# Jobs of 64 places of an expert layer: the fold by matmul becomes plain transposes, and ScalarE and VectorE add the two halves

## The chip, the cores and the metric

One core of a Trainium2 chip runs the whole program. The metric is the device time of one execution in microseconds (us), the median of several. TensorE (PE), VectorE (DVE), ScalarE (ACT) and GpSimd (POOL) each run their own instruction list in order and wait for one another by semaphores; SyncE (SP) issues the loads of the weights.

## What is computed

A decoder of two layers on 256 tokens of width 1024 in float32: an mLSTM mixer with a dense SwiGLU, then an attention mixer with a mixture of experts, top 2 of 8. The change is in the mixture of experts. Its reference, cut:

```python
def moe_swiglu(h, w_router, w_gu, w_down):
    def fn(t):
        logits = (t @ w_router).astype(jnp.float32)
        top_v, top_i = lax.top_k(logits, TOP_K)
        ...
        gu = jnp.einsum('nd,edf->nef', t, w_gu)
        act = jax.nn.silu(gu[..., :FFN_EXPERT]) * gu[..., FFN_EXPERT:] * gate[..., None].astype(t.dtype)
        return jnp.einsum('nef,efd->nd', act, w_down)
```

With FFN_EXPERT = 3584 each expert has 11 million gate, up and down weights, 44 MB in float32; all eight are read.

## The kernel before

**Slots.** The weights come in slots of 1 MB (128 x 2048 float32), numbered through the program. For each slot SP issues one load into `raw` (a ring of 7), ScalarE copies it, rounded, into `w_hi` (a ring of 4, L740), VectorE subtracts the two into `w_lo`, which lies over `raw` (L1338), and TensorE multiplies with both parts. `s_used` counts the slots that TensorE has finished: the load of slot n waits for slot n-7, ScalarE's copy of slot n for slot n-4. `s_hi` and `s_lo` count copies and subtractions.

**Jobs.** A job is one expert with the tokens gathered for it: 28 up slots (gate and up weights) and 14 down slots. The four larger experts are jobs of 128 places (kind 0): activations are split in hi and lo parts, three products a piece (`mm3`), 12 matmuls of 512 columns a slot. The four smaller are jobs of 64 places (kind 1): the hi part of the 64 tokens stands in columns 0 to 63 and the lo part in columns 64 to 127 of one stationary operand (`both`, `at_b`), so that two products a piece do, 8 matmuls a slot. The output then has 128 rows: row t is the sum of the high part of token t, row t+64 that of its low part, and the two have to be added.

**Phases.** The up slots of one job run with the down slots of the job before it, in the order up, up, down, with m = 0 to 13 and (c, h) = divmod(m, 2): h = 0 computes 512 gate columns into bank 0, h = 1 the 512 up columns into bank 1. Jobs of 128 and 64 places alternate. After a first phase that has up slots of a 128-job alone there are seven mixed phases, and at the end 14 down slots alone. Four of the seven have `up == 1`: the 64-phases, 42 slots each; the three others are the 128-phases. In three of the 64-phases the tokens of the next job are gathered too (`gather`, banks 7, `rows_g`, `ht_hi`, `ht_lo`).

**The 64-phase, for each c.** ScalarE copies bank 0 to `sg` (L785) and bank 1 to `av` (L793). `folded(c)` on TensorE multiplies each of their 8 blocks of 128 columns with `fold`, a 128 x 64 matrix of two identities one over the other: this transposes and adds the two halves at once, and the gate and the up part share one bank (L1992). `silu_b(c)` on ScalarE takes Silu from the bank into `sgt` (L752); `product_b(c)` on VectorE multiplies it with the up part in the bank into `avt` (L1358); `high_b(c)` on ScalarE rounds it into `at_b` (L756), and `low_b(c)` on VectorE writes the rest beside it (L1365). `at_b` is what the down slots of the following phase multiply with.

**Order.** It is written by hand. Each engine's phase calls `split(m)`, which splits slots until slot m of the phase is done, and puts the small work between; AHEAD = 3, TURN = 4, and `last` is the second up slot of m. The lines of the calls for h = 0, c > 0 of a 64-phase in the kernel before:

```python
# ScalarE
split(last + AHEAD)
used(last)
...
a(sg[:, c % 2, :], B[0][:, :], ACT.Copy).then_inc(s_bg, 1)
if c:
    high_b(c - 1, 0)
# VectorE
split(last + 2)
product_b(c - 1, 0)
split(last + AHEAD)
```

Of the kernel before, what the change touches and what calls it, by code (L numbers as in the profile page):

```python
# [20 lines left out]
P = 128  # L21
# [16 lines left out]
CAP_B = 64  # L38
# [5 lines left out]
TURN = 4  # L44
# [13 lines left out]
def trunk(nc, x, packed, wts, moe, norm_ffn1, norm_final, out):  # L58
# [114 lines left out]
    def sem(name):  # L173
        return ctx.enter_context(nc.semaphore(name))
# [42 lines left out]
    s_gah, s_gal = sem("gathered_hi"), sem("gathered_lo")  # L217
    s_gc, s_gates = sem("place_gates_copied"), sem("token_gates_ready")
    s_bg, s_bu, s_bt = sem("b_gate_copied"), sem("b_up_copied"), sem("b_folded")
    s_bsilu, s_bact, s_bhi, s_blo = sem("b_silu_done"), sem("b_act_done"), sem("b_at_hi_ready"), sem("b_at_lo_ready")  # L220
    s_yh, s_yl, s_scat, s_fin = sem("y_hi_ready"), sem("y_lo_ready"), sem("scattered"), sem("final_ready")


# [38 lines left out]

    def down_slot(d, paired):
        return 3 * d + 2 if paired else d

    block = ctx.enter_context(nc.Block())

# [149 lines left out]
    def _(act):  # L417
# [310 lines left out]
        def phase(i, first, up, up_plus, down, gather, gather_job):  # L728


            paired = up is not None and down is not None
            length = (UP_SLOTS if up is not None else 0) + (DOWN_SLOTS if down is not None else 0)
            nxt = [TURN]

            def split(m):
                while nxt[0] <= m and (up is not None or nxt[0] < length):
                    n = first + nxt[0]
                    act.wait_ge(landed[n % RAW], i * (16 * 2 * JOB_SLOTS // RAW) + 16 * (n // RAW + 1))
                    act.wait_ge(s_used, i * (2 * JOB_SLOTS) + (n - SPLIT + 1))
                    a(w_hi[:, n % SPLIT, :], raw[:, n % RAW, :], ACT.Copy).then_inc(s_hi, 1)  # L740
                    nxt[0] += 1

            def used(m):
                act.wait_ge(s_used, i * (2 * JOB_SLOTS) + (first + m + 1))

            def high_a(c, plus):
                act.wait_ge(s_tp, (i + plus) * 7 + (11 + c + 1))
                a(at_hi[:, 4 * c * P:(4 * c + 4) * P], B[4 + c % 2][:, :], ACT.Copy).then_inc(s_tph, 1)

            def silu_b(c, plus):  # L750
                act.wait_ge(s_bt, (i + plus) * 7 + (c + 1))
                a(sgt[:, c % 2, :], B[4 + c % 2][:, 0:4 * CAP_B], ACT.Silu).then_inc(s_bsilu, 1)  # L752

            def high_b(c, plus):
                act.wait_ge(s_bact, (i + plus) * 7 + (c + 1))
                a(at_b[:, 4 * c * P:(4 * c + 4) * P].rearrange("p (k t) -> p k t", k=4)[:, :, 0:CAP_B],  # L756
                  avt[:, c % 2, :].rearrange("p (k t) -> p k t", k=4), ACT.Copy).then_inc(s_bhi, 1)

            for m in range(DOWN_SLOTS):
                c, h = divmod(m, 2)  # L760
                if up is None:
                    split(down_slot(m, paired) + AHEAD)
                    if m == 0:
                        high_b(6, 0)
                    continue
                last = up_slot(c, h, 1, paired)
                if up == 0 and h == 0:
                    split(last + AHEAD)
                    used(last)
                    act.wait_ge(s_mul, (i + up_plus) * 7 + (12 + c))  # L770
                    a(sg[:, 0, :], B[0][:, :], ACT.Silu).then_inc(s_silu, 1)
                    if c:
                        high_a(c - 1, up_plus)
                elif up == 0:
                    split(last + AHEAD)
                    if c == 0 and down == 1:
                        high_b(6, 0)
                elif h == 0:
                    split(last + AHEAD)
                    used(last)  # L780
                    if c == 0:
                        act.wait_ge(s_mul, i * 7 + (12 + 7))
                    if c >= 2:
                        act.wait_ge(s_bt, i * 7 + (c - 1))
# [3 lines that stand above are left out]
                    else:  # L788
                        high_a(6, 0)
                else:  # L790
                    split(last + AHEAD)
                    used(last)
                    a(av[:, c % 2, :], B[1][:, :], ACT.Copy).then_inc(s_bu, 1)  # L793
                    if gather is not None and m == gather + 4:
                        gathered_rows(1, B[7], gather_job * 2)
                    if c < 6:
                        split(last + AHEAD + 2)
                        silu_b(c, 0)
                if m == 3 and down is not None:
                    places_copied(i * 2 + (down + 1), up)  # L800
                if gather is not None:
                    if m == gather + 3 or (m == gather + 4 and up == 0):
                        gathered_rows(m - gather - 3, B[7], gather_job * 2)
                    if m in (gather + 5, gather + 7):
                        gathered_high((m - gather - 5) // 2, B[7], gather_job * 2, 1 - up)
            split(length - 1 + AHEAD)
            if down is not None:
                act.wait_ge(s_gc, i * 2 + (down + 1))
                for h in range(2):
                    if h == 0:  # L810
                        act.wait_ge(s_y, i * 2 + (9 + down + 1))
                    else:
                        used(length - 1)
                    a(y_hi[:, h * 512:(h + 1) * 512], B[2 + h][:, :], ACT.Copy, scale=gcol[:, down:down + 1]).then_inc(s_yh, 1)
            if up == 1:
                silu_b(6, 0)
            split(length - 1 + TURN)

        phase(0, N0, 0, 0, None, 3, 1)
        act.wait_ge(s_tab, 1)  # L820
# [15 lines left out]
    def _(dve):  # L836
# [492 lines left out]
        def phase(i, first, up, up_plus, down, gather, gather_job):  # L1329
# [17 lines left out]
            def product_a(c):  # L1347
# [2 lines left out]
                dve.wait_ge(s_tp, (i + up_plus) * 7 + (11 + c))  # L1350
                v.tensor_tensor(av[:, 0, :], sg[:, 0, :], B[1][:, :], ALU.mult).then_inc(s_mul, 1)

            def product_b(c, plus):
                dve.wait_ge(s_bsilu, (i + plus) * 7 + (c + 1))
                if c >= 2:
                    dve.wait_ge(s_bhi, (i + plus) * 7 + (c - 1))
                    dve.wait_ge(s_blo, (i + plus) * 7 + (c - 1))
                v.tensor_tensor(avt[:, c % 2, :], sgt[:, c % 2, :], B[4 + c % 2][:, 4 * CAP_B:8 * CAP_B],  # L1358
                                ALU.mult).then_inc(s_bact, 1)

            def low_b(c, plus):
                dve.wait_ge(s_bact, (i + plus) * 7 + (c + 1))
# [13 lines left out]
            for m in range(DOWN_SLOTS):  # L1376
# [16 lines left out]
                elif h == 0:  # L1393
                    if c:
                        split(last + 2)
                        product_b(c - 1, 0)
                    split(last + AHEAD)
                    if c == 0:
                        low_a(6, 0)
                else:  # L1400
# [15 lines left out]
            if down is not None:  # L1416
                dve.wait_ge(s_gc, i * 2 + (down + 1))
                for h in range(2):
                    dve.wait_ge(s_yh, i * 4 + (2 * down + h + 1))
                    v.scalar_tensor_tensor(y_lo[:, h * 512:(h + 1) * 512], B[2 + h][:, :], gcol[:, down:down + 1],  # L1420
                                           y_hi[:, h * 512:(h + 1) * 512].bitcast(F32), ALU.mult, ALU.subtract).then_inc(s_yl, 1)
                if up == 1:
                    product_b(6, 0)
                    split(length - 1 + TURN)
                for n, bank in enumerate((6, 7, 1, 5)):
                    t, half = divmod(n, 2)
                    dve.wait_ge(s_scat, i * 8 + (4 * down + n + 1))
                    dve.wait_ge(s_xu, i * 8 + (4 * down + 9 + n))
# [27 lines left out]
    def _(pe):  # L1456
# [511 lines left out]
        def phase(i, first, up, up_plus, down, gather_at, gather_job, following):  # L1968
# [10 lines left out]
                    ins = nc.tensor.transpose(B[4 + c % 2][:, j * P:(j + 1) * P], av[:, 0, j * P:(j + 1) * P], ident[:])  # L1979
                ins.then_inc(s_tp, 1)  # L1980

            def folded(c):
                pe.wait_ge(s_bg, i * 7 + (c + 1))
                pe.wait_ge(s_bu, i * 7 + (c + 1))
                if c >= 2:
                    pe.wait_ge(s_bact, i * 7 + (c - 1))
                else:
                    pe.wait_ge(s_tpl, i * 7 + (11 + 7))
                for half, src in enumerate((sg, av)):
                    for j in range(4):  # L1990
                        to = (4 * half + j) * CAP_B
                        ins = mm(B[4 + c % 2][:, to:to + CAP_B], src[:, c % 2, j * P:(j + 1) * P], fold[:],  # L1992
                                 start=True, stop=True)
                ins.then_inc(s_bt, 1)

            for m in range(DOWN_SLOTS):
                c, h = divmod(m, 2)
                if up is not None:
                    if m == 1 and down is not None:
                        pe.wait_ge(s_xu, i * 8 + (4 * down + 11))  # L2000
                    if m == 2 and down is not None:
                        pe.wait_ge(s_xu, i * 8 + (4 * down + 12))
                    if c and up == 0:
# [10 lines left out]
                if down is not None:  # L2014
                    down_part(i, first + down_slot(m, paired), m, down)
                if h == 1 and up == 1:
                    folded(c)
                if m == 2 and paired:
                    places(i * 2 + (down + 1))
                if gather_at is not None:  # L2020
# [22 lines left out]
                pe.wait_ge(s_mul, (i + up_plus) * 7 + (12 + 7))  # L2043
                pe.wait_ge(s_tpl, (i + up_plus) * 7 + (11 + 6))
            else:
                pe.wait_ge(s_bact, i * 7 + 6)
            if up is None:
                pe.wait_ge(s_xu, i * 8 + 16)
            if paired:
                pe.wait_ge(s_sgc, i * 2 + (down + 2))  # L2050
            for n, b in enumerate((6, 7, 1, 5)):
                t, half = divmod(n, 2)
                pe.wait_ge(s_yl, i * 4 + (2 * down + half + 1))
                sel = selt[:, down, t * P:(t + 1) * P]
                mm(B[b][:, :], sel, y_hi[:, half * 512:(half + 1) * 512], start=True, stop=False)
# [93 lines left out]
```

## Time and profile before

| | |
|---|---|
| median of 3 runs | 1441.38 us (1440.57 to 1446.83) |
| the profiled execution | 1444.14 us, its span 1442.4 us, mean granted clock 0.986 |
| instructions in the span | 19065 |
| read from HBM | 429 MB |
| mixed phases | 622.04 to 1389.36 us of the span, by VectorE's subtractions |

The span is the time from the first to the last instruction of the profile. Busy times are of one engine; two instructions that overlap in an engine's pipeline count once. TensorE's ends are modelled, so that 100% busy means that the next matmul always started before the modelled end of the one before. "PEld" is the load of the stationary operand, "<-" in brackets names what ended an idle time.

### The profile page before, as it was taken

The page shows a single profiled execution, that of the slowest core. Times are in us where ns is not written, and L with a number is a line of the kernel's source. Part 1 is how long each engine was busy: PE and PEld are TensorE (multiplying, and loading weights), DVE is VectorE, ACT ScalarE, POOL GpSimd, SP SyncE. Part 2 cuts the span into 40 slices and gives each one's busy share as a digit, 9 for nine tenths or more (in the row PEclk, how much of TensorE's full clock was granted, in tenths as well). Part 3 has the DMA queues.
Part 4 walks back from the last instruction along what each step waited for, and adds up shares of the span by engine and source line. Part 5 has one row for each costly group of instructions (what it writes and reads, how often), then busy time and mean ns, then how long its engine had stood idle before and what let it go on. Part 6 is the DMA issues. An engine that isn't in the chain of part 4 may idle for free.

```text
span 1442.4 us, 19065 instructions
## 1 busy us (share of the span) xinstructions
PE 1397.5 (97%) x6994; PEld 1149.6 (80%) x6994; DVE 1183.8 (82%) x1090; ACT 1022.2 (71%) x1065; POOL 42.3 (3%) x97
## 2 busy tenths in 40 slices
PE   7999999999999989999999999999999999999997
PEld 6987888888985468788888878888878888878874
DVE  6855645537757769899999999999999999999987
ACT  5546544435547847688888888887888887887875
POOL 7000000001000010000000000000000000000000
PEclk9999999999999989999999999999999999999999
DMA  7443555554620037899999999999999999999985
GB/s 306 166 159 126 191 179 200 175 181 156 247 90 29 1 132 289 325 379 421 406 407 398 395 386 408 403 412 398 393 398 395 409 415 395 391 413 384 422 353 237
DMA packets 59708, 431.69 MB, mean 299 GB/s; under 512 B 6624, under 2 KB 6624, under 8 KB 7520
## 3 DMA queue, kind: packets, MB, share of 16 engines
q1 hardware_dynamic: 59472, 429.95, 76.3%
q8 instruction: 57, 0.93, 0.3%
q10 hardware_dynamic: 144, 0.52, 0.1%
q14 instruction: 35, 0.29, 0.1%
HBM read 429.40 MB, written 1.05 MB: 298 GB/s over the span
## 4 chain that ended last, share of the span: by engine, by line
PE 89%; DVE 4%; DMA 3%; ACT 2%; issue 2%; POOL 0%; DVEq 0%; POOLq 0%; ACTq 0%; SPq 0%
PE bank L1461 19%; PE bank L1463 19%; PE bank L1462 19%; PE bank L1930 6%; PE bank L1931 6%; PE bank L1949 3%; PE bank L1992 3%; PE bank L1950 3%; DMA raw<-in_moe 2%; PE bank L1806 2%; PE bank L1832 2%; DVE w_lo L1338 2%; PE bank L1901 1%; PE bank L1816 1%; PE bank L1979 1%
## 5 line engine op out<-in xcount | busy, mean ns | idle before, releaser
L1338 DVE TENSOR_TENSOR w_lo<-raw,w_hi 128x2048 fp32r<-128x2048 f32 x332 | 748.8, 2286 | 44.3 <-ACT w_hi L740 41.7
L740 ACT ACTIVATE w_hi<-raw 128x2048 fp32r<-128x2048 f32 x332 | 632.4, 1919 | 133.1 <-PE bank L1463 59.3
L1461 PE MATMUL bank<-w_hi,ht_hi 128*128 128x512 f32 (+1 forms) x768 | 300.0, 391 | 0.9 <-DVE ht_lo L877 0.9
L1463 PE MATMUL bank<-w_hi,ht_lo 128*128 128x512 f32 (+1 forms) x768 | 296.7, 386 | 0.0
L1462 PE MATMUL bank<-w_lo,ht_hi 128*128 128x512 f32 (+1 forms) x768 | 296.4, 386 | 0.0
L845 DVE TENSOR_TENSOR w_lo<-raw,w_hi 128x2048 fp32r<-128x2048 f32 x74 | 168.8, 2288 | 110.2 <-ACT w_hi L428 110.2
L428 ACT ACTIVATE w_hi<-raw 128x2048 fp32r<-128x2048 f32 x74 | 141.3, 1918 | 93.3 <-PE bank L1463 93.0
L1930 PE MATMUL bank<-w_hi,ht_hi 128*128 128x512 f32 x448 | 177.4, 396 | 1.4 <-DVE w_lo L1338 1.4
L1931 PE MATMUL bank<-w_lo,ht_hi 128*128 128x512 f32 x448 | 174.8, 390 | 0.0
L1461 PEld LDWEIGHTS bank<-w_hi,ht_hi 128*128 128x128 f32 x768 | 144.8, 189 | 29.8 <-issue 1.4
L1463 PEld LDWEIGHTS bank<-w_hi,ht_lo 128*128 128x128 f32 x768 | 144.7, 188 | 29.5
L1462 PEld LDWEIGHTS bank<-w_lo,ht_hi 128*128 128x128 f32 x768 | 144.9, 189 | 28.2
L1461 PE MATMUL bank<-w_hi,at_hi 128*128 128x512 f32 x312 | 122.6, 393 | 2.2 <-DVE w_lo L1338 2.1
L1463 PE MATMUL bank<-w_hi,at_lo 128*128 128x512 f32 x312 | 121.5, 390 | 0.0
L1462 PE MATMUL bank<-w_lo,at_hi 128*128 128x512 f32 x312 | 121.4, 389 | 0.0
L1930 PEld LDWEIGHTS bank<-w_hi,ht_hi 128*128 128x128 f32 x448 | 84.2, 188 | 19.9 <-DVE w_lo L1338 2.7
L1931 PEld LDWEIGHTS bank<-w_lo,ht_hi 128*128 128x128 f32 x448 | 84.2, 188 | 17.0
L1949 PE MATMUL bank<-w_hi,at_b 128*128 128x512 f32 x224 | 91.5, 408 | 1.2 <-DVE w_lo L1338 1.0
L1950 PE MATMUL bank<-w_lo,at_b 128*128 128x512 f32 x224 | 88.8, 397 | 0.0
L1461 PEld LDWEIGHTS bank<-w_hi,at_hi 128*128 128x128 f32 x312 | 58.6, 188 | 16.6 <-DVE w_lo L1338 4.9
L1463 PEld LDWEIGHTS bank<-w_hi,at_lo 128*128 128x128 f32 x312 | 58.6, 188 | 12.4
L1462 PEld LDWEIGHTS bank<-w_lo,at_hi 128*128 128x128 f32 x312 | 58.6, 188 | 11.8
(325 smaller groups left out, 1679.7 us busy)
## 6 DMA issues: line engine op xcount, KB each, us to landing
raw<-in_moe SPq DMA_DIRECT2D x336, 1024.0 KB, 7.6
raw<-in_wts SPq DMA_DIRECT2D x71, 1024.0 KB, 4.9
xs<-in_x SPq DMA_DIRECT2D x2, 512.0 KB, 4.0
out<-xn SPq DMA_DIRECT2D x2, 512.0 KB, 2.6
pk<-in_packed SPq DMA_DIRECT2D x1, 517.0 KB, 5.9
g1b<-in_norm_ffn ACTq DMA_DIRECT2D x1, 512.0 KB, 4.5
gfb<-in_norm_final SPq DMA_DIRECT2D x1, 512.0 KB, 10.0
```

What stands on the lines that cost most here:

```text
L428: a(w_hi[:, n % SPLIT, :], raw[:, n % RAW, :], ACT.Copy).then_inc(s_hi, 1)
L740: a(w_hi[:, n % SPLIT, :], raw[:, n % RAW, :], ACT.Copy).then_inc(s_hi, 1)
L845: v.tensor_tensor(w_lo[:, n % RAW, :], raw[:, n % RAW, :], w_hi[:, n % SPLIT, :].bitcast(F32), ALU.subtract).then_inc(s_lo, 1)
L1338: v.tensor_tensor(w_lo[:, n % RAW, :], raw[:, n % RAW, :], w_hi[:, n % SPLIT, :].bitcast(F32), ALU.subtract).then_inc(s_lo, 1)
L1461: mm(out_, sh, mh, start=first, stop=False)
L1462: mm(out_, sh, ml, start=False, stop=False)
L1463: return mm(out_, sl, mh, start=False, stop=last)
L1930: mm(bank[:, :], both, weights(w_hi, n, 512)[:, k, :], start=kk == 0, stop=False)
L1931: ins = mm(bank[:, :], both, weights(w_lo, n, 512)[:, k, :], start=False, stop=kk == 7)
L1949: mm(B[2 + half][:, :], at_b[:, block], weights(w_hi, n, 1024)[:, k, w], start=first, stop=False)
L1950: ins = mm(B[2 + half][:, :], at_b[:, block], weights(w_lo, n, 1024)[:, k, w], start=False, stop=last)
L1992: ins = mm(B[4 + c % 2][:, to:to + CAP_B], src[:, c % 2, j * P:(j + 1) * P], fold[:], start=True, stop=True)
```

## The change

In a 64-phase the 8 fold products of each c become 8 transposes of full 128 x 128 blocks (`turned_b`), the gate part into bank 4, the up part into bank 5 (bank 1 for the last c). `high_parts(c)` on ScalarE copies the high halves of both banks into `sgt` and `avt`; `sums_b(c)` on VectorE adds the low halves from the banks; `silu_b` then works in SBUF in place, and `product_b` has both operands in SBUF. The calls move: `high_parts(c)` stands where `silu_b(c)` stood, `silu_b(c-1)` after the next split on ScalarE; `sums_b(c-1)` stands where `product_b(c-1)` stood on VectorE, and `product_b(c-1)` after the next split. TensorE's wait for bank 4 is now `s_bsum` of c-1. The four scatter products of a 128-job's down part use banks 6, 7, 5, 1 instead of 6, 7, 1, 5.

The diff, cut to its core:

```diff
+
+    def b_banks(c):
+
+        return B[4], B[1 if c == 6 else 5]
+
+    def scatter_banks(down):
+
+        return (6, 7, 5, 1) if down == 0 else (6, 7, 1, 5)
...
+            def high_parts(c):
+
+                act.wait_ge(s_bt, i * 7 + (c + 1))
+                if c >= 2:
+                    act.wait_ge(s_bact, i * 7 + (c - 1))
+                    act.wait_ge(s_blo, i * 7 + (c - 1))
+                for bank, dst in zip(b_banks(c), (sgt, avt)):
+                    a(dst[:, c % 2, :].rearrange("p (k t) -> p k t", k=4),
+                      bank[:, :].rearrange("p (k o t) -> p k o t", k=4, o=2)[:, :, 0, :], ACT.Copy).then_inc(s_bcopy, 1)
+
             def silu_b(c, plus):
-                act.wait_ge(s_bt, (i + plus) * 7 + (c + 1))
-                a(sgt[:, c % 2, :], B[4 + c % 2][:, 0:4 * CAP_B], ACT.Silu).then_inc(s_bsilu, 1)
+                act.wait_ge(s_bsum, (i + plus) * 14 + (2 * c + 1))
+                a(sgt[:, c % 2, :], sgt[:, c % 2, :], ACT.Silu).then_inc(s_bsilu, 1)
...
                 elif h == 0:
                     split(last + AHEAD)
+                    if c:
+                        silu_b(c - 1, 0)
                     used(last)
...
                     if c < 6:
                         split(last + AHEAD + 2)
-                        silu_b(c, 0)
+                        high_parts(c)
...
             if up == 1:
+                high_parts(6)
+            split(length - 1 + TURN)
+            if up == 1:
                 silu_b(6, 0)
-            split(length - 1 + TURN)
...
+            def sums_b(c, plus):
+
+                for n, (bank, dst) in enumerate(zip(b_banks(c), (sgt, avt))):
+                    dve.wait_ge(s_bcopy, (i + plus) * 14 + (2 * c + n + 1))
+                    sums = dst[:, c % 2, :].rearrange("p (k t) -> p k t", k=4)
+                    v.tensor_tensor(sums, sums, bank[:, :].rearrange("p (k o t) -> p k o t", k=4, o=2)[:, :, 1, :],
+                                    ALU.add).then_inc(s_bsum, 1)
+
             def product_b(c, plus):
                 dve.wait_ge(s_bsilu, (i + plus) * 7 + (c + 1))
-                if c >= 2:
-                    dve.wait_ge(s_bhi, (i + plus) * 7 + (c - 1))
-                    dve.wait_ge(s_blo, (i + plus) * 7 + (c - 1))
-                v.tensor_tensor(avt[:, c % 2, :], sgt[:, c % 2, :], B[4 + c % 2][:, 4 * CAP_B:8 * CAP_B],
-                                ALU.mult).then_inc(s_bact, 1)
+                dve.wait_ge(s_bsum, (i + plus) * 14 + (2 * c + 2))
+                v.tensor_tensor(avt[:, c % 2, :], sgt[:, c % 2, :], avt[:, c % 2, :], ALU.mult).then_inc(s_bact, 1)
...
                 elif h == 0:
                     if c:
                         split(last + 2)
+                        sums_b(c - 1, 0)
+                    split(last + AHEAD)
+                    if c:
                         product_b(c - 1, 0)
-                    split(last + AHEAD)
...
                 if up == 1:
+                    sums_b(6, 0)
+                    split(length - 1 + TURN)
                     product_b(6, 0)
                     split(length - 1 + TURN)
-                for n, bank in enumerate((6, 7, 1, 5)):
+                for n, bank in enumerate(scatter_banks(down)):
                     t, half = divmod(n, 2)
...
-            def folded(c):
+            def turned_b(c):
+
                 pe.wait_ge(s_bg, i * 7 + (c + 1))
                 pe.wait_ge(s_bu, i * 7 + (c + 1))
-                if c >= 2:
-                    pe.wait_ge(s_bact, i * 7 + (c - 1))
+                if c:
+                    pe.wait_ge(s_bsum, i * 14 + 2 * c)
                 else:
                     pe.wait_ge(s_tpl, i * 7 + (11 + 7))
-                for half, src in enumerate((sg, av)):
+                for bank, src in zip(b_banks(c), (sg, av)):
                     for j in range(4):
-                        to = (4 * half + j) * CAP_B
-                        ins = mm(B[4 + c % 2][:, to:to + CAP_B], src[:, c % 2, j * P:(j + 1) * P], fold[:],
-                                 start=True, stop=True)
+                        ins = nc.tensor.transpose(bank[:, j * P:(j + 1) * P], src[:, c % 2, j * P:(j + 1) * P], ident[:])
                 ins.then_inc(s_bt, 1)
...
                 if down is not None:
                     down_part(i, first + down_slot(m, paired), m, down)
                 if h == 1 and up == 1:
-                    folded(c)
+                    turned_b(c)
...
             else:
-                pe.wait_ge(s_bact, i * 7 + 6)
+                pe.wait_ge(s_bsum, i * 14 + 12)
             if up is None:
                 pe.wait_ge(s_xu, i * 8 + 16)
             if paired:
                 pe.wait_ge(s_sgc, i * 2 + (down + 2))
-            for n, b in enumerate((6, 7, 1, 5)):
+            for n, b in enumerate(scatter_banks(down)):
                 t, half = divmod(n, 2)
+                if up == 1 and n == 3:
+                    pe.wait_ge(s_bsum, i * 14 + 14)
                 pe.wait_ge(s_yl, i * 4 + (2 * down + half + 1))
                 sel = selt[:, down, t * P:(t + 1) * P]
                 mm(B[b][:, :], sel, y_hi[:, half * 512:(half + 1) * 512], start=True, stop=False)
```

ScalarE's list in the first 64-phase, from the copy of `av` for c = 0 on. `w_hi` is a slot's rounding copy; before:

```order
L793 ACTIVATE av<-bank 128x512
L740 ACTIVATE w_hi<-raw 128x2048 x2
L752 ACTIVATE sgt<-bank 128x256
L740 ACTIVATE w_hi<-raw 128x2048
L785 ACTIVATE sg<-bank 128x512
L756 ACTIVATE at_b<-avt 128x4x64
L740 ACTIVATE w_hi<-raw 128x2048 x3
```

The same place of the changed kernel:

```order
L813 ACTIVATE av<-bank 128x512
L748 ACTIVATE w_hi<-raw 128x2048 x2
L765 ACTIVATE sgt<-bank 128x256
L765 ACTIVATE avt<-bank 128x256
L748 ACTIVATE w_hi<-raw 128x2048
L770 ACTIVATE sgt<-sgt 128x256
L805 ACTIVATE sg<-bank 128x512
L774 ACTIVATE at_b<-avt 128x4x64
L748 ACTIVATE w_hi<-raw 128x2048 x3
```

Silu went from ahead of the single `w_hi` to behind it, two copies took its old place, and the copy into `at_b` stands where it stood, with three `w_hi` behind it.

VectorE's list at the same c (`w_lo` is a slot's subtraction); before:

```order
L1338 TENSOR_TENSOR w_lo<-raw,w_hi 128x2048 x5
L1358 TENSOR_TENSOR avt<-sgt,bank 128x256
L1338 TENSOR_TENSOR w_lo<-raw,w_hi 128x2048 x2
L1365 TENSOR_TENSOR at_b<-avt,at_b 128x4x64
L1338 TENSOR_TENSOR w_lo<-raw,w_hi 128x2048 x2
```

The same place of the changed kernel:

```order
L1360 TENSOR_TENSOR w_lo<-raw,w_hi 128x2048 x5
L1380 TENSOR_TENSOR sgt<-sgt,bank 128x256
L1380 TENSOR_TENSOR avt<-avt,bank 128x256
L1360 TENSOR_TENSOR w_lo<-raw,w_hi 128x2048
L1386 TENSOR_TENSOR avt<-sgt,avt 128x256
L1360 TENSOR_TENSOR w_lo<-raw,w_hi 128x2048
L1392 TENSOR_TENSOR at_b<-avt,at_b 128x4x64
L1360 TENSOR_TENSOR w_lo<-raw,w_hi 128x2048 x2
```

Two additions stand where the product stood, and the product into `avt` has moved behind one more `w_lo`: one `w_lo` follows it before `at_b`'s lower part, where two did. The `w_lo` behind the product is that of the slot whose `w_hi` is the first of the three behind `at_b` in ScalarE's list.

## Rows read from the trace of the kernel before

**Rows 1.** The page's head and its parts 1 and 2.

```profile
span 1442.4 us, 19065 instructions
PE 1397.5 (97%) x6994; PEld 1149.6 (80%) x6994; DVE 1183.8 (82%) x1090; ACT 1022.2 (71%) x1065; POOL 42.3 (3%) x97
...
PEclk9999999999999989999999999999999999999999
```

**Rows 2.** Stretches: length, PE, PEld, DVE, ACT, POOL busy, PE clock, DMA share, GB/s.

```profile
622.04:728.97 106.93, 106.93 (x532) 90.33 (x532) 101.51 (x61) 92.68 (x76) 0.00 (x0) 1.00 1.01 408
728.97:840.59 111.62, 111.62 (x517) 92.11 (x516) 106.23 (x67) 90.16 (x66) 0.00 (x0) 1.00 0.99 400
840.59:949.65 109.06, 107.19 (x527) 89.40 (x526) 104.32 (x66) 92.80 (x76) 0.00 (x0) 1.00 1.00 400
949.65:1060.78 111.13, 111.13 (x515) 91.70 (x514) 106.14 (x67) 89.94 (x67) 0.00 (x0) 1.00 1.00 399
1060.78:1169.80 109.02, 107.89 (x530) 89.84 (x529) 104.46 (x67) 92.96 (x76) 0.00 (x0) 1.00 1.00 403
1169.80:1281.04 111.24, 111.24 (x514) 91.56 (x513) 106.16 (x66) 89.98 (x67) 0.00 (x0) 1.00 0.99 399
1281.04:1389.36 108.32, 106.87 (x515) 87.12 (x514) 103.22 (x63) 91.22 (x72) 0.00 (x0) 1.00 1.00 407
```

**Rows 3.** The chain that ended last, 622 to 700 us, pieces: start us, us, what.

```profile
632.26 0.44 PE bank L1979 x4
641.81 1.73 PE bank L1992 x16
```

**Rows 4.** Waits, 622 to 1390 us: us in total, times, longest.

```profile
ACT w_hi L740 <- DMA raw<-in_moe: 45.5, 80, 1.8
ACT w_hi L740 <- PE bank L1463: 43.4, 56, 1.6
DVE w_lo L1338 <- ACT w_hi L740: 32.2, 68, 1.6
```

**Rows 5.** Groups by line and shape: busy, mean ns of one, idle before.

```profile
L709 ACT ACTIVATE rows_g<-bank 128x512 f32<-128x512 f32 x16 | 9.5, 593 | 2.9 <-PE bank L1901 2.9
L714 ACT ACTIVATE ht_hi<-bank 128x512 fp32r<-128x512 f32 x8 | 4.7, 592 | 0.3 <-PE bank L1915 0.3
L1315 DVE TENSOR_TENSOR ht_lo<-bank,ht_hi 128x512 fp32r<-128x512 f32 x8 | 5.5, 685 | 1.2 <-ACT ht_hi L714 1.1
L1320 DVE TENSOR_TENSOR ht_hi<-bank,ht_hi 128x256 fp32r<-128x256 f32 x8 | 3.3, 414 | 0.0
L752 ACT ACTIVATE sgt<-bank 128x256 f32<-128x256 f32 x28 | 10.3, 367 | 0.0
L1979 PE MATMUL bank<-ident,av 128*128 128x128 f32 x112 | 16.8, 272 | 0.0
```

**Rows 6.** VectorE in order of time, from 1341 us: start us, us.

```profile
1351.91 2.29 DVE L1338 TENSOR_TENSOR w_lo<-raw,w_hi 128x2048 fp32r<-128x2048 f32 x1 [0.27 <-ACT w_hi L740]
1354.12 0.41 DVE L1358 TENSOR_TENSOR avt<-sgt,bank 128x256 f32<-128x256 f32 x1
1354.45 2.29 DVE L1338 TENSOR_TENSOR w_lo<-raw,w_hi 128x2048 fp32r<-128x2048 f32 x1
1356.99 2.29 DVE L1338 TENSOR_TENSOR w_lo<-raw,w_hi 128x2048 fp32r<-128x2048 f32 x1 [0.25 <-ACT w_hi L740]
```

**Rows 7.** ScalarE in order of time, the same stretch.

```profile
1352.45 1.92 ACT L740 ACTIVATE w_hi<-raw 128x2048 fp32r<-128x2048 f32 x1 [0.30 <-DMA raw<-in_moe]
1354.27 0.57 ACT L785 ACTIVATE sg<-bank 128x512 f32<-128x512 f32 x1
1354.75 0.41 ACT L756 ACTIVATE at_b<-avt 128x256 fp32r<-128x256 f32 x1
1355.05 1.91 ACT L740 ACTIVATE w_hi<-raw 128x2048 fp32r<-128x2048 f32 x1
```

**Rows 8.** VectorE, ScalarE and TensorE in order of time, around 1397 us.

```profile
1397.61 0.41 DVE L1358 TENSOR_TENSOR avt<-sgt,bank 128x256 f32<-128x256 f32 x1
1398.05 0.42 ACT L756 ACTIVATE at_b<-avt 128x256 fp32r<-128x256 f32 x1 [0.78 <-DVE avt L1358]
1397.08 0.80 PE L2055 MATMUL bank<-y_hi,selt 128*128 128x512 f32 x1 [2.89 <-DVE y_lo L1420]
1400.66 0.63 PE L1949 MATMUL bank<-w_hi,at_b 128*128 128x512 f32 x1
1401.09 0.63 PE L1950 MATMUL bank<-w_lo,at_b 128*128 128x512 f32 x1
1406.32 0.39 PE L1949 MATMUL bank<-w_hi,at_b 128*128 128x512 f32 x1
1406.55 0.39 PE L1950 MATMUL bank<-w_lo,at_b 128*128 128x512 f32 x1
```

**Rows 9.** Busy time by stretch around that gap, columns as in group 2.

```profile
1396.00:1400.00 4.00, 2.92 (x7) 2.32 (x8) 4.00 (x5) 1.69 (x2) 0.00 (x0) 0.50 0.86 354
1404.00:1408.00 4.00, 4.00 (x19) 3.21 (x18) 2.34 (x2) 4.00 (x3) 0.00 (x0) 1.00 0.76 266
1412.00:1416.00 4.00, 4.00 (x19) 3.13 (x18) 4.00 (x3) 3.44 (x2) 0.00 (x0) 1.00 1.01 424
```

More of the change, by code:

```diff
@@ L219, in trunk @@
     s_bg, s_bu, s_bt = sem("b_gate_copied"), sem("b_up_copied"), sem("b_folded")
-    s_bsilu, s_bact, s_bhi, s_blo = sem("b_silu_done"), sem("b_act_done"), sem("b_at_hi_ready"), sem("b_at_lo_ready")
+    s_bcopy, s_bsum, s_bsilu, s_bact, s_bhi, s_blo = sem("b_high_copied"), sem("b_summed"), sem("b_silu_done"), sem("b_act_done"), sem("b_at_hi_ready"), sem("b_at_lo_ready")
     s_yh, s_yl, s_scat, s_fin = sem("y_hi_ready"), sem("y_lo_ready"), sem("scattered"), sem("final_ready")
@@ L1999, in phase @@
                     if m == 1 and down is not None:
-                        pe.wait_ge(s_xu, i * 8 + (4 * down + 11))
+                        pe.wait_ge(s_xu, i * 8 + (4 * down + (12 if down else 11)))
                     if m == 2 and down is not None:
```

## The prediction

> **What bounds the kernel now.** I read the head of the page first: TensorE is busy for 97% of the span, at full granted clock nearly throughout [rows 1]. That alone would say that work taken off TensorE is time gained. The busy time by stretch says more. In the four 64-phases the VectorE column holds 101.5, 104.3, 104.5 and 103.2 us of 106.9, 109.1, 109.0 and 108.3, and TensorE's column is 107 to 108 there [rows 2]. So VectorE has 5.4, 4.7, 4.6 and 5.1 us free in a 64-phase, 19.8 us in the four together. The loads are the third candidate: they move 400 to 408 GB/s in these phases [rows 2], and the best short stretch has 424 [rows 9]. A phase of 42 slots is 44.0 MB, so at 424 GB/s it can't take less than 103.9 us. Three resources stand within 5% of each other. The waits agree: VectorE waits for ScalarE's `w_hi` 68 times, 32.2 us over all mixed phases, ScalarE waits for loads 45.5 us and for TensorE to free a slot about as long [rows 4]. Nobody waits long for anybody. In such a kernel what counts is where the next engine's free time is spent.
>
> **What is removed.** A fold of 16 passes takes 1.73 us of the chain, four transposes of the same block size take 0.44 us [rows 3]. Eight transposes are then 0.88 us, so TensorE gives back 0.85 us per c, and with 4 phases of 7 c that is 28 x 0.85 = 24 us. This is paid out only where TensorE is the last to be ready.
> The rows also show each of these transposes with a duration of 272 ns [rows 5]; the four overlap, which is why four cost 0.44 us and not 1.09. The Trainium skill ("TensorE: Matmul & The Clock Gate", Part 4: PE-mode transpose) gives about 275 ns for a transpose in a kernel's context. Read as the spacing, 8 transposes would be 2.2 us, 0.47 us more than the fold, and the edit would cost 28 x 0.47 = 13 us instead of saving 24; the chain's 0.44 us for four speaks for the shorter value, which I take.
>
> **What is added on ScalarE.** Two copies of 128 x 256 per c out of a bank, 0.37 us each by the nearest row (the old Silu from a bank; the copy of 512 columns is 0.59) [rows 5]. ScalarE has 13 to 17 us free in each 64-phase [rows 2], and 7 x 2 x 0.37 = 5.2 us fit. Silu's new place reads SBUF; no row shows a Silu there, the copy into `at_b` out of SBUF takes 0.41 [rows 7], so between 0.37 and 0.5, hidden as well. Cover gone, all of this would be at most 28 x 0.9 = 25 us.
>
> **What is added on VectorE.** Two additions of 128 x 256 per c. The row that is like them, a strided bank operand of that size, has 0.414 us [rows 5], and an operation of this size delays its successor by 0.33 us (1354.12 to 1354.45) [rows 6]. Bounds 0.33 and 0.41; I take 0.33. 28 x 2 x 0.33 = 18.5 us. The product in SBUF stays at 0.41. By itself this would just fit into the 19.8 us that VectorE has free.
>
> **The move, and the wait that it makes.** Here lies the forecast. Take m = 2c. Before, VectorE's product for c-1 came ahead of the `w_lo` of slot last+3. ScalarE's copy into `at_b`, which waits for that product, stands ahead of the `w_hi` of slot last+4. So VectorE had one whole `w_lo` (2.29 us) to do while ScalarE did `at_b` and that `w_hi`. In rows: the product at 1354.12, `w_lo` at 1354.45, meanwhile `at_b` at 1354.75 and `w_hi` at 1355.05, which ends at 1356.96, and the next `w_lo` starts at 1356.99 after 0.25 us of waiting [rows 6, 7]. Only once did ScalarE wait for the product [rows 8].
> In the changed order the product stands behind the `w_lo` of last+3, and the next thing on VectorE's list is the `w_lo` of last+4. That one needs the `w_hi` of last+4, which stands on ScalarE's list behind `at_b`, which waits for the product. Whatever the other engines do, VectorE must therefore stand idle from the end of the product until `at_b` and a whole `w_hi` are done:
> - product's end to `at_b`'s start: 1397.61 + 0.41 = 1398.02 to 1398.05, 0.03 us [rows 8];
> - `at_b` to the next `w_hi`: 1354.75 to 1355.05, 0.30 us [rows 7];
> - `w_hi`: 1.92 us [rows 7]; its end to the `w_lo`: 0.03 us.
>
> Sum 2.28 us. It occurs at m = 2, 4, ... 12 in each 64-phase, 24 times (the product of c = 6, at the end of the phase, is followed by other work): 24 x 2.28 = 54.7 us. In three of the phases ScalarE has more work between `at_b` and that `w_hi`: once `rows_g` and twice `ht_hi`, about 0.49 us each net of overlap (0.59 alone [rows 5]), 9 x 0.49 = 4.4; behind `ht_hi`, VectorE has `ht_lo` to do (0.65 net of 0.685 [rows 5]), which fills part of six of the gaps: 6 x 0.65 = 3.9. Net +0.5. So 55 us of forced idle time in place of the 19.8 us of loose idle time. Of the latter, most ends when VectorE is the last one, as slots are then loaded and freed ahead of it: I keep 2 us in all (bounds 0 and 13).
>
> **The sum.** VectorE's busy time in the four phases is 413.5 us [rows 2]. 413.5 + 18.5 + 55.2 + 2 = 489 us against the 433.3 us that the phases take now: +56 us. A check for one c: six `w_lo` of 2.25 (2.21 and 2.29 in the rows [rows 6]), `low_b` 0.33, two sums 0.66, product 0.41, idle 2.28 make 17.2 us per six slots. The loads need 6.29 MB / 424 GB/s = 14.8 us and TensorE 56 matmuls of 0.23 us [rows 8] and 0.88, 13.8 us. VectorE is the bound by more than 2 us.
> Part comes back in the three 128-phases. There TensorE is the bound (111.6 of 111.6 us) and VectorE is free for 5.4, 5.0 and 5.1 us [rows 2]; VectorE arrives late there and can regain its lead over TensorE, at most those 5 us, and I take half, 2.5 each: -7.5 us. After the last 64-phase nothing comes back.
> TensorE now idles 17.2 - 13.8 = 3.4 us per six slots, mostly in one piece, before the late slot. A gap of 2.89 us is followed by a granted clock of 0.50 (1.2 of 2.4 GHz) and matmuls 0.43 us apart instead of 0.23 [rows 8, 9]. Work at half clock for some 6 us costs TensorE about 3 us, which the gap of 3.4 us just holds; it can make a slot late for the `w_hi` that waits for it. I add 3 us in all (bounds 0 and 12).
> The scatter banks and TensorE's new waits (for sums made six slots earlier) are free: cover for them is a whole period of 17 us.
> 56 - 7.5 + 3 = 51.5 us. The profiled execution took 1444.1 us, its span is 1442.4, the median is 1441.4; I add to the median: **1493 us**.
>
> **The rivals.**
> - *No net change.* The gap is filled after all, or hidden by TensorE's lead, so that only the sums count: 18.5 us on VectorE against 19.8 us free, 0 to +7 us, about 1444. For it: VectorE's lead of a slot or so over TensorE exists at each phase's start. Against it: the lead is used up once, and the gap comes every six slots. Chance 0.07.
> - *Faster.* TensorE is the bound everywhere, as its 97% suggests, and the forced gap isn't there: -24 us, 1417 us. Its point of decision: VectorE must still finish a 64-phase in under the 107 to 108 us of TensorE's column, and it would need 104 + 4.6 already without any gap. The loads' 103.9 us allow at most 5 us per phase, 1421. Chance 0.04.
> - *TensorE is the bound and transposes are dear*: 28 x (8 x 0.272 - 1.73) = +12.5 us by the durations in the rows, 1454 us. Chance 0.02. The figure of the Trainium skill's page named above would give about the same, +13.
> - *The clock.* The gaps bring the half clock in most periods and TensorE joins VectorE on the path. At half clock for half of the time TensorE needs 13.8 x 1.5 = 20.7 us for six slots, 3.5 more than VectorE; over 24 periods that is +84 us on top at the worst, and 25 us on top if it occurs in a third: 1518 us. Against it: the slower TensorE is, the shorter its gap. Chance 0.08.
>
> **How the numbers follow.** Forecast 0.79, the others 0.07, 0.04, 0.02, 0.08. The forecast's own range is 1475 to 1512: up by 7.5 for no lead regained, 11 for idle time that stays elsewhere and down by the same 7.5 and by up to 10 for gaps that start late, not all at once; taking in a part of the clock's case and of smaller gaps the range is 1470 to 1520. 0.5% is 7 us here, about what a measurement can tell from no change. Faster by over 0.5%: 0.05; within 0.5%: 0.07; slower: 0.88.
>
> **What would show it.** In the changed profile each product into `avt` should be followed on VectorE by an idle time of about 2.3 us that ends with ScalarE's `w_hi`, 24 times; ScalarE's `at_b` should show waits for the product; the 64-phases should take 118 to 124 us, the 128-phases 108 to 111; the loads should fall to about 360 GB/s in the 64-phases; the chain should hold VectorE and ScalarE; eight transposes should take 0.9 us. The forecast is wrong if the `w_lo` after the product starts within 1 us, or if TensorE stays without gaps in the 64-phases.

## The result

The changed kernel takes 1494.41 us (median of 4, 1488.65 to 1495.01), the kernel before 1443.39 (median of 4): a ratio of 1.0346, 95% interval 1.0325 to 1.0368. It is 51 us slower; forecast were 1493 us and +51.5.

The profiled execution is the shortest of the four, 1488.65 us with a span of 1486.9. Its page, the head and parts 1 and 4:

```profile
span 1486.9 us, 18816 instructions
PE 1386.8 (93%) x6770; PEld 1124.9 (76%) x6770; DVE 1198.6 (81%) x1146; ACT 1035.7 (70%) x1121; POOL 42.1 (3%) x97
...
PE 65%; DVE 17%; issue 11%; ACT 5%; DMA 1%; DVEq 0%; POOL 0%; ACTq 0%; POOLq 0%; SPq 0%
```

The same line of part 4 before:

```profile
PE 89%; DVE 4%; DMA 3%; ACT 2%; issue 2%; POOL 0%; DVEq 0%; POOLq 0%; ACTq 0%; SPq 0%
```

TensorE's busy time fell by 11 us against [rows 1], VectorE's rose by 15, and VectorE's share of the chain went from 4% to 17%. The same seven phases as in [rows 2], with the same columns (length; PE, PEld, DVE, ACT, POOL busy; granted clock, DMA share, GB/s); the first, third, fifth and seventh are the 64-phases:

```profile
617.87:738.00 120.13, 105.99 (x486) 85.52 (x486) 104.96 (x73) 96.23 (x89) 0.00 (x0) 0.99 0.97 378
738.00:848.82 110.82, 110.09 (x504) 90.30 (x504) 106.53 (x70) 89.57 (x69) 0.00 (x0) 1.00 0.97 384
848.82:970.69 121.87, 106.49 (x483) 85.00 (x482) 107.82 (x80) 96.56 (x89) 0.00 (x0) 0.99 0.96 372
970.69:1081.52 110.83, 110.08 (x504) 90.29 (x504) 106.52 (x70) 89.46 (x69) 0.00 (x0) 1.00 0.98 386
1081.52:1203.49 121.97, 106.74 (x483) 84.85 (x482) 107.90 (x80) 96.56 (x89) 0.00 (x0) 0.99 0.97 376
1203.49:1314.93 111.44, 111.44 (x504) 91.58 (x504) 106.57 (x70) 89.82 (x68) 0.00 (x0) 0.98 0.97 381
1314.93:1435.02 120.09, 106.94 (x467) 84.76 (x466) 106.09 (x76) 94.84 (x85) 0.00 (x0) 0.96 0.95 376
```

The 64-phases add up to 484.1 us against 433.3, +50.8. The three 128-phases are 333.1 against 334.0. In the 64-phases VectorE is busy for 426.8 us (413.5 before) and idle for 57.3 (19.8 before): of the 50.8 us, 13.3 are work and 37.5 are idle time. The phases of this execution begin 4.2 us earlier than in the trace before (617.87 against 622.04), ahead of any changed instruction, which is why its span is only 44.5 us longer.

One c of the last 64-phase. VectorE in order of time (start us, us, and in brackets the idle time before and its releaser):

```profile
1393.04 0.42 DVE L1380 TENSOR_TENSOR sgt<-sgt,bank 128x256 f32<-128x256 f32 x1
1393.37 0.42 DVE L1380 TENSOR_TENSOR avt<-avt,bank 128x256 f32<-128x256 f32 x1
1393.70 2.29 DVE L1360 TENSOR_TENSOR w_lo<-raw,w_hi 128x2048 fp32r<-128x2048 f32 x1
1395.90 0.42 DVE L1386 TENSOR_TENSOR avt<-sgt,avt 128x256 f32<-128x256 f32 x1
1398.62 2.29 DVE L1360 TENSOR_TENSOR w_lo<-raw,w_hi 128x2048 fp32r<-128x2048 f32 x1 [2.29 <-ACT w_hi L748]
```

ScalarE over the same time:

```profile
1393.49 0.42 ACT L770 ACTIVATE sgt<-sgt 128x256 f32<-128x256 f32 x1
1393.82 0.58 ACT L805 ACTIVATE sg<-bank 128x512 f32<-128x512 f32 x1
1396.36 0.42 ACT L774 ACTIVATE at_b<-avt 128x256 fp32r<-128x256 f32 x1 [1.96 <-DVE avt L1386]
1396.68 5.51 ACT L748 ACTIVATE w_hi<-raw 128x2048 fp32r<-128x2048 f32 x3
```

Read them together. The product ends at 1396.32; `at_b`, which had waited 1.96 us for it, starts 0.04 us later, the first of three `w_hi` at 1396.68, and VectorE gets its next `w_lo` at 1398.62. In [rows 6, 7] the same pair of operations ran while VectorE did a `w_lo`. Grouped, from 622 to 1390 us (us in total, times, longest):

```profile
DVE w_lo L1360 <- ACT w_hi L748: 56.8, 42, 2.8
PEld bank L1492 <- DVE w_lo L1360: 54.2, 23, 3.5
ACT w_hi L748 <- PE bank L1494: 51.7, 61, 1.9
PE bank L1492 <- DVE w_lo L1360: 44.9, 21, 3.0
ACT at_b L774 <- DVE avt L1386: 40.9, 21, 2.0
```

VectorE's wait rose from 32.2 us [rows 4] to 56.8, in fewer and longer pieces, `at_b`'s wait for the product is new, and TensorE now waits for `w_lo` in turn. ScalarE's Silu also waits for the first addition now (24.8 us in 21 times). In the first experiment below it still does so for 18.5 us while the loss is gone, so this wait by itself is not what costs.

### The profile page after: what moved, and what is told of

Read it like the earlier page. It is cut to its first block, busy times and chain, and to the rows that moved or that the text cites. A ratio compares the mean times of both kernels' runs of the same rounds, so it can differ in the third digit from the quotient of the medians.

```text
span 1486.9 us, 18816 instructions
## 1 busy us (share of the span) xinstructions
PE 1386.8 (93%) x6770; PEld 1124.9 (76%) x6770; DVE 1198.6 (81%) x1146; ACT 1035.7 (70%) x1121; POOL 42.1 (3%) x97
## 4 chain that ended last, share of the span: by engine, by line
PE 65%; DVE 17%; issue 11%; ACT 5%; DMA 1%; DVEq 0%; POOL 0%; ACTq 0%; POOLq 0%; SPq 0%
PE bank L1492 16%; PE bank L1494 16%; PE bank L1493 16%; DVE w_lo L1360 12%; ACT w_hi L748 3%; PE bank L1980 3%; PE bank L1981 3%; PE bank L1837 2%; PE bank L1863 2%; DMA raw<-in_moe 1%; PE bank L1847 1%; PE bank L1962 1%; PE bank L1961 1%; PE bank L1932 1%; PE bank L2010 1%
## 5 line engine op out<-in xcount | busy, mean ns | idle before, releaser
L1492 PE MATMUL bank<-w_hi,at_hi 128*128 128x512 f32 x312 | 128.9, 413 | 50.6 <-DVE w_lo L1360 50.6
L1494 PE MATMUL bank<-w_hi,at_lo 128*128 128x512 f32 x312 | 126.1, 404 | 0.0
L1493 PE MATMUL bank<-w_lo,at_hi 128*128 128x512 f32 x312 | 126.0, 404 | 0.0
```

The lines of the kernel that those rows point to most:

```text
L1492: mm(out_, sh, mh, start=first, stop=False)
L1493: mm(out_, sh, ml, start=False, stop=False)
L1494: return mm(out_, sl, mh, start=False, stop=last)
```

## The experiments

Six kernels, each timed beside the kernel before on the same chip.

**The copy into `at_b` behind the first `w_hi`.** The changed kernel with one move on ScalarE:

```diff
                     a(sg[:, c % 2, :], B[0][:, :], ACT.Copy).then_inc(s_bg, 1)
-                    if c:
-                        high_b(c - 1, 0)
-                    else:
+                    if not c:
                         high_a(6, 0)
                 else:
+                    split(last + 1)
+                    if c:
+                        high_b(c - 1, 0)
                     split(last + AHEAD)
```

> The changed kernel with one move on ScalarE: in a 64-phase the copy into at_b stands behind the first w_hi of the next split instead of ahead of it, so that this w_hi no longer waits for VectorE's product. The sums, the transposes and all else stay. Theory of the forced idle time: the 24 gaps of 2.29 us (55 us) vanish from VectorE, the product is followed at once by w_lo; VectorE's busy time of 105 to 108 us per 64-phase is then what is left, beside 104 us of loads, so each 64-phase takes 107 to 110 us and the whole 1436 to 1448 us. Rival, that the additions on VectorE and the copies on ScalarE are what costs: the gaps close but the time stays above 1475 us. Rival, that TensorE is the bound once the gap is gone: 1443 - 24 = 1419 us.

Measured: 1438.48 us (median of 12), ratio 0.9973, interval 0.9957 to 0.9989. Against the changed kernel's ratio of 1.0346 the move is worth 3.7% of the kernel before, all of the loss and a little more. VectorE at the same place of the last 64-phase:

```profile
1359.56 0.42 DVE L1381 TENSOR_TENSOR sgt<-sgt,bank 128x256 f32<-128x256 f32 x1
1359.89 0.41 DVE L1381 TENSOR_TENSOR avt<-avt,bank 128x256 f32<-128x256 f32 x1
1360.22 2.29 DVE L1361 TENSOR_TENSOR w_lo<-raw,w_hi 128x2048 fp32r<-128x2048 f32 x1
1362.42 0.42 DVE L1387 TENSOR_TENSOR avt<-sgt,avt 128x256 f32<-128x256 f32 x1
1362.76 2.29 DVE L1361 TENSOR_TENSOR w_lo<-raw,w_hi 128x2048 fp32r<-128x2048 f32 x1
```

The product is followed by `w_lo` 0.34 us after its own start. The four 64-phases:

```profile
618.14:724.25 106.11, 103.90 (x486) 84.54 (x486) 104.51 (x74) 96.50 (x89) 0.00 (x0) 1.00 1.01 415
...
835.07:942.87 107.80, 104.47 (x483) 83.93 (x482) 107.18 (x80) 95.91 (x89) 0.00 (x0) 1.00 1.01 412
...
1053.72:1161.53 107.81, 104.60 (x483) 83.93 (x482) 107.19 (x80) 95.68 (x89) 0.00 (x0) 1.00 1.01 413
...
1272.48:1380.22 107.74, 103.22 (x467) 80.98 (x466) 105.93 (x76) 94.79 (x84) 0.00 (x0) 1.00 1.01 412
```

They take 429.5 us, 3.9 less than before, and VectorE is idle for 0.6 to 1.8 us in each: it is the nearest bound, with the loads at 412 to 415 GB/s close behind. The rival of dear additions and copies falls (it asked for over 1475 us), and so does the one of TensorE as the bound (1419 us). Of the kernels that leave nothing out, this one had the lowest ratio.

**The product alone moved.** The kernel before, with no added work:

```diff
-                    if c:
-                        split(last + 2)
-                        product_b(c - 1, 0)
                     split(last + AHEAD)
+                    if c:
+                        product_b(c - 1, 0)
```

> The kernel before with the one move on VectorE alone: the product into avt stands behind the w_lo of slot last+3 instead of ahead of it. Fold products, Silu from the bank and everything else as before; no work is added. Theory of the forced idle time: 24 gaps of about 2.28 us, with ht_lo in six of them, 55 us of idle time in place of the 20 us of loose idle time in the 64-phases, so +30 to +37 us against before (the additions' 13 us of the changed kernel are missing): 1473 to 1481 us. Rival, that the sums and copies are what costs: no change, 1440 to 1448 us.

Measured: 1480.39 us (median of 4), ratio 1.0256, interval 1.0231 to 1.0280: 38.5 us more than the 1441.88 of the kernel before in the same set. Two of its 64-phases:

```profile
619.95:738.83 118.88, 110.80 (x534) 91.41 (x534) 101.22 (x61) 92.36 (x77) 0.00 (x0) 0.99 0.96 376
...
1310.64:1426.71 116.07, 107.28 (x515) 87.29 (x514) 102.07 (x63) 90.32 (x73) 0.00 (x0) 1.00 0.98 388
```

VectorE's busy time is that of [rows 2] or less (102.07 against 103.22 us in the last phase), and it is idle for 14 us there instead of 5. One instruction, moved behind one other, makes nearly three quarters of the whole loss (2.56% of 3.46% by the ratios) without any new work.

**The additions cut to a sixteenth.** The first experiment with only 4 of the 64 columns of each block in both operands of the sums, so that 60 columns of each low half are left out; the first of the two changed lines:

```diff
-                    sums = dst[:, c % 2, :].rearrange("p (k t) -> p k t", k=4)
+                    sums = dst[:, c % 2, :].rearrange("p (k t) -> p k t", k=4)[:, :, 0:4]
```

> The kernel of the first run of this set with the additions on VectorE cut to 4 of 64 columns per block (so most low halves are left out of the sums); every instruction, wait and order stays. It prices the additions: if VectorE is the bound in the 64-phases, 56 additions at about 0.24 us less each give 10 to 14 us back against the first run; if the loads (104 us per phase) are the bound, nothing to 4 us; if TensorE is, nothing.

Measured: 1433.77 us, ratio 0.9932 (0.9909 to 0.9956), 4.7 us less than the first experiment. A 64-phase of each kind:

```profile
837.64:943.72 106.08, 103.68 (x483) 84.23 (x482) 104.78 (x79) 96.01 (x88) 0.00 (x0) 1.00 1.01 413
...
1272.75:1378.89 106.14, 102.44 (x467) 81.15 (x466) 104.15 (x75) 94.91 (x84) 0.00 (x0) 1.00 1.01 413
```

An addition takes 0.16 us here instead of 0.41. VectorE's busy time falls by 2.4 and 1.8 us in these two phases, the phases by 1.7 and 1.6, and VectorE has some idle time again while the loads stay at 413 GB/s. Over the seven phases ScalarE waits for loads for 27.2 us instead of 14.2. The 10 to 14 us that I gave for VectorE as the sole bound did not come; the gain lies between that and the 0 to 4 us of the loads. So both share the bound, as far as these figures tell.

**Control: the `at_b` move in the kernel before.** The first diff, applied to the kernel before.

> The kernel before with the one move on ScalarE that the best run so far has (the copy into at_b behind the first w_hi of the next split); fold products, the product's old place and all else as before. It tells whether the 3.4 us that the changed kernel with that move gained on the kernel before come from the move or from TensorE's lighter work. In the kernel before no engine waits for at_b, so by the theory the move is worth nothing: within 2 us of before, 1440 to 1444 us. Rival: the move itself helps ScalarE start w_hi sooner (0.3 us a c), 1435 to 1439 us.

Measured: 1444.40 us (median of 12), ratio 1.0004 (0.9991 to 1.0017). The move is worth nothing where no engine waits for `at_b`. The 0.3% that the first experiment gains on the kernel before are therefore put down to the change's own work, lighter on TensorE and heavier on VectorE; no run splits them further.

**Filling TensorE's gap.** The changed kernel with idle work on TensorE in the gap that the late slot leaves:

```diff
+                if h == 1 and up == 1 and c:
+                    pe.wait_ge(s_bg, i * 7 + (c + 1))
+                    pe.wait_ge(s_bsum, i * 14 + 2 * c)
+                    for j in range(24):
+                        nc.tensor.transpose(B[4][:, (j % 4) * P:(j % 4 + 1) * P], sg[:, c % 2, (j % 4) * P:(j % 4 + 1) * P], ident[:])
                 if down is not None:
                     down_part(i, first + down_slot(m, paired), m, down)
```

> The changed kernel with 24 more transposes on TensorE per c (c over 0) in the 64-phases, written to bank 4 and overwritten later, placed right ahead of the late slot, so in TensorE's gap of about 3 us. They do no useful work and take about 24 x 0.11 = 2.6 us, so TensorE's gap shrinks to under 1 us and the granted clock should stay at 1.0. If the half clock after the gaps costs time (my +3 us, bounds 0 and 12), this kernel is faster than the changed one by 2 to 8 us, 1486 to 1492 us; if the half clock is hidden in the gap, the same as the changed one, 1492 to 1497 us; if the fillers run over the gap, slower.

Measured: 1497.53 us, ratio 1.0383 (1.0368 to 1.0398). Its second and last 64-phases:

```profile
852.55:977.67 125.12, 121.56 (x627) 100.93 (x626) 108.18 (x79) 96.52 (x89) 0.00 (x0) 0.99 0.95 364
...
1323.15:1443.24 120.09, 118.17 (x611) 97.30 (x610) 106.09 (x76) 94.17 (x85) 0.00 (x0) 1.00 0.98 382
```

In the phases that gather tokens the fillers run over the gap (125.1 us against 121.9), so the whole time says nothing of the clock. The last phase, without a gather, does: 120.09 us at a mean granted clock of 1.00 here, 120.09 us at 0.96 in the changed kernel. There the clock falls to half (1.2 of 2.4 GHz) behind three of the six gaps: it is 0.50 in the stretches 1352 to 1354, 1386 to 1388 and 1420 to 1422 us. In both kernels the `w_lo` behind the gap starts every 16.92 or 16.93 us, whatever the clock, so that the slower work of TensorE costs nothing in this phase. For the other three phases the idle time of VectorE gives a bound, as every 64-phase is VectorE's busy time and its idle time: 57.3 us idle in the four together, 55.1 of them in the forced gaps. At most 2.2 us are left for the clock and everything else.

**The lower part of `at_b` on GpSimd.** The first experiment with `low_b` taken from VectorE's list and put into GpSimd's, same operands and waits, in a loop over rounds and c:

```diff
+            pool.wait_ge(s_bact, i * 7 + (c + 1))
+            pool.wait_ge(s_bhi, i * 7 + (c + 1))
+            ...
+            g.tensor_tensor(both[:, :, CAP_B:P], avt[:, c % 2, :].rearrange("p (k t) -> p k t", k=4),
+                            both[:, :, 0:CAP_B].bitcast(F32), ALU.subtract).then_inc(s_blo, 1)
```

> The changed kernel with the move on ScalarE (at_b's copy behind the first w_hi), and low_b, the subtraction that writes at_b's lower part, done by GpSimd instead of VectorE. In the run without this, VectorE had 0.6 to 1.8 us free in a 64-phase, so it was the bound there. 28 x 0.33 = 9 us leave VectorE; the loads (104 us of 107.8) allow 3 to 4 us per phase, so by the theory 1430 to 1435 us, like the run with the small sums (1433.8). Rival: GpSimd's work on SBUF slows VectorE's long subtractions beside it, or its result comes late for the down slots: 1438 us or more.

Measured: 1439.88 us (median of 12), ratio 0.9985 (0.9970 to 1.0001), not better than without it. The operation on GpSimd, and VectorE's `w_lo` beside it, from 622 to 1400 us (times, busy us, mean ns, idle time before):

```profile
L428 POOL TENSOR_TENSOR at_b<-avt,at_b 128x256 fp32r<-128x256 f32 x28 | 94.7, 3381 | 770.0 <-ACT at_b L792 770.0
```

```profile
L1379 DVE TENSOR_TENSOR w_lo<-raw,w_hi 128x2048 fp32r<-128x2048 f32 x297 | 675.0, 2315 | 18.5 <-ACT w_hi L766 16.5
```

The same group in the first experiment:

```profile
L1361 DVE TENSOR_TENSOR w_lo<-raw,w_hi 128x2048 fp32r<-128x2048 f32 x297 | 666.6, 2284 | 17.8 <-ACT w_hi L748 17.4
```

`w_lo` grew by 31 ns on the mean. By the mean durations that is 297 x 0.031 = 9.2 us, by the busy times 8.4; what was taken off VectorE is 28 x 0.33 = 9.2. The growth is not spread evenly. In the experiment's trace, `w_lo` by itself (ns: shortest, median, longest), one operation of GpSimd and the `w_lo` that starts during it:

```profile
L1379 DVE TENSOR_TENSOR w_lo<-raw,w_hi x297: 2276/2286/2832, 623.3 to 1393.0; 128x2048 fp32r<-128x2048 f32 x149
```

```profile
648.26 2.21 POOL L428 TENSOR_TENSOR at_b<-avt,at_b 128x256 fp32r<-128x256 f32 x1 [116.01 <-ACT at_b L792]
```

```profile
649.96 2.65 DVE L1379 TENSOR_TENSOR w_lo<-raw,w_hi 128x2048 fp32r<-128x2048 f32 x1
```

The median, 2286 ns, is within 3 ns of the first experiment's 2283. 21 of the `w_lo` take 2.65 to 2.83 us, and each of them starts while GpSimd is at its subtraction; together they are 8.8 us over 2.29 each. Beside the six longer records of GpSimd (3.8 and 11.4 us) `w_lo` keeps its 2.29 us. GpSimd's 28 records have a median of 2.21 us; the longer ones raise the mean to 3.38. My expectation of 1430 to 1435 us was wrong, its first rival held: the delay lies where GpSimd's operation lies. That it arises in SBUF is not shown. The other half of that rival, a result that comes late, is out, as the trace has no engine that waits for GpSimd's operation.

## Why the prediction was right, and which terms were off

- **The wait that the move makes.** Forecast: 24 gaps of 2.28 us that end with ScalarE's `w_hi`. Measured: 24, of 2.29 us in the plain periods; 2.77 where `rows_g` lies between, 0.97 + 1.11 around `ht_lo`, close to the 2.77 and 2.12 that the terms for them come to. The first two experiments show it from both sides: without the gap 1438 us, with the gap alone 1480. One wait of each of the two other kinds:

```profile
683.71 2.29 DVE L1360 TENSOR_TENSOR w_lo<-raw,w_hi 128x2048 fp32r<-128x2048 f32 x1 [2.77 <-ACT w_hi L748]
...
699.32 0.69 DVE L1337 TENSOR_TENSOR ht_lo<-bank,ht_hi 128x512 fp32r<-128x512 f32 x1 [0.97 <-ACT ht_hi L722]
701.12 2.29 DVE L1360 TENSOR_TENSOR w_lo<-raw,w_hi 128x2048 fp32r<-128x2048 f32 x1 [1.11 <-ACT w_hi L748]
```

- **The loose idle time** was to shrink to 2 us; total idle time is 57.3 us where 57.2 were forecast.
- **The additions' 18.5 us** were too many. Each delays its successor by 0.33 us as forecast (1393.04, 1393.37, 1393.70), but VectorE's busy time in the four phases rose by 13.3 us. The pair for the last c falls behind the end of each stretch, which leaves 48 additions, 15.8 us; and a `w_lo` that doesn't wait takes 2.20 us until its successor instead of 2.29, so fewer waits (26 instead of 45 in the 64-phases) shorten the rest by some 1.7 us. That leaves 0.8 us without a source. The 64-phases came to 484.1 instead of 489 us.
- **The lead regained in the 128-phases, -7.5 us,** was the worst term. They went from 334.0 to 333.1 us: VectorE's idle time there fell by 2.0 us, from 15.5 to 13.5, and its busy time rose by 1.1, as the additions of the last c fall there. The step that failed is to take VectorE's free time as lead that can be regained. 14.4 of the 15.5 us before and 13.0 of the 13.5 us now are waits for `w_hi`, whose ring of four follows TensorE, and TensorE itself is busy for 331.6 of the 333.1 us.
- **The clock, +3 us:** nothing in the one phase where it could be seen by itself, and at most 2.2 us in the four. The additions and the clock made the forecast too long, by 5.2 and up to 3 us, the lead made it too short, by 6.6 us; that the total came out within 2 us is in part luck, as they cancel.
- **TensorE's 24 us** are not paid out in the changed kernel, and even without the gap only 3.4 us arrive. VectorE, with the additions, is busy for 424.8 of the 429.5 us of the 64-phases there, and the loads run at 412 to 415 GB/s, where 424 GB/s, the earlier row, would make a phase 103.9 us.
- **The transposes' price.** TensorE in the period before the one shown above, three rows of the changed kernel:

```profile
1384.04 0.50 PE L1492 MATMUL bank<-w_hi,at_hi 128*128 128x512 f32 x1 [2.80 <-DVE w_lo L1360]
1388.50 0.60 PE L2023 MATMUL bank<-ident,sg 128*128 128x128 f32 x4
1388.93 0.60 PE L2023 MATMUL bank<-ident,av 128*128 128x128 f32 x4
```

  Four transposes start 0.43 us before the next four, so eight are 0.86 us, against the 0.88 forecast; the next matmul starts at 1389.29 already, 0.79 us after the first transpose. The Trainium skill's figure ("TensorE: Matmul & The Clock Gate", Part 4: PE-mode transpose), about 275 ns for a block of 128 x 128 in bf16, is near the duration of one in the rows before (272 ns), but not the spacing; that rival is out. The first row also shows the gap of TensorE at the late slot, 2.80 us.
- Loads at "about 360 GB/s" in the 64-phases were 372 to 378, and the 128-phases were at the upper end of the 108 to 111 us named, one of them 0.4 above it.
- Three figures of the working don't come out of its rows: ScalarE's free time in the 64-phases is 14.3 to 17.1 us [rows 2], not 13 to 17; in the clock's rival a third of 84 us is 28, not 25; and the factor of 1.5 there is for half of the work at half clock, not for half of the time. The forecast rests on none of them.

## What to carry to other kernels

Ask of every instruction that is moved in a hand-written order what the other engine has queued behind the one that waits for it. If A's next work needs something that stands on B's list behind a wait for A's last instruction, the two engines take turns, and the price is B's whole stretch each time, however free both engines look by their busy shares. The cure here was one move: the waiting instruction went behind the work that the other engine needs next.

## What was unexpected of the hardware

A subtraction of 128 x 256 took 2.21 us on GpSimd by the median of 28 records, 0.42 us on VectorE. 21 of VectorE's subtractions of 128 x 2048, each started during one of GpSimd's, took 2.65 to 2.83 us instead of 2.29; all the others kept their length. 24 transposes in each gap of TensorE held the granted clock of the last 64-phase at 1.00, where it was 0.96 without them. A load rate of 412 to 415 GB/s over whole phases of 108 us is above the 400 to 408 of the kernel before, with the same bytes.
